# Expert blocks that add their rows into one sum per token, and a last stage divided anew between the engines

**Trace summary.** The page is one execution under the profiler, slowest core; times in us unless marked ns, Lnnn a source line. Parts: engine busy times, 40 slices in busy tenths (PEclk is TensorE's granted clock), DMA queues, the critical chain, the costliest instruction groups (busy, mean ns, idle before and its releaser), DMA issues.

```text
span 1454.9 us, 19370 instructions
## 1 busy us (share of the span) xinstructions
PE 1308.5 (90%) x6536; PEld 1039.0 (71%) x6536; DVE 904.5 (62%) x1359; ACT 689.3 (47%) x1087; POOL 106.9 (7%) x86
## 2 busy tenths in 40 slices
PE   4899999999997888989989945999999999999962
PEld 2579888888874556778878844777777777777720
DVE  5521111111016666666678867999999999999848
ACT  3521111211216677750021113888888888888722
POOL 0000000000000000000000000111111111111064
PEclk9899999999998999999999976999999999999986
DMA  9321112223329631004453386789942565196163
GB/s 360 125 87 35 59 31 56 87 80 108 101 80 372 244 122 59 2 30 130 124 182 125 130 316 229 293 294 398 388 188 89 191 248 207 67 390 220 43 239 121
DMA packets 115069, 241.97 MB, mean 166 GB/s; under 512 B 15892, under 2 KB 45332, under 8 KB 112968
## 3 DMA queue, kind: packets, MB, share of 16 engines
q1 hardware_dynamic: 98568, 196.06, 37.9%
q0 software_dynamic: 6192, 22.55, 4.5%
q10 hardware_dynamic: 10256, 22.64, 4.0%
HBM read 198.16 MB, written 43.06 MB: 166 GB/s over the span
## 4 chain that ended last, share of the span: by engine, by line
PE 83%; DVE 10%; DMA 3%; issue 2%; ACT 1%; SPq 0%; DVEq 0%; POOL 0%; POOLq 0%; ACTq 0%
PE ps L1417 19%; PE ps L1419 19%; PE ps L1418 19%; PE ps L1687 4%; PE ps L1688 3%; PE ps L1691 3%; PE ps L1500 3%; DMA A<-in_ada_w_dram 2%; PE ps L1565 2%; PE ps L1525 2%; PE ps L1380 1%; DVE hh L1328 1%; PE ps L1485 1%; PE ps L1551 1%; PE ps L1677 1%
## 5 line engine op out<-in xcount | busy, mean ns | idle before, releaser
L1309 DVE TENSOR_TENSOR RL<-EXP,RH 128x1024 fp32r<-128x1024 f32 x312 | 367.5, 1219 | 11.0 <-ACT RH L843 8.6
L843 ACT CAST RH<-EXP 128x1024 fp32r x312 | 325.2, 1051 | 78.4 <-PE ps L1691 39.7
L961 DVE TENSOR_TENSOR WL<-WR,WH 128x2048 fp32r<-128x2048 f32 x20 | 45.8, 2291 | 238.6 <-ACT WH L709 238.6
L1417 PE MATMUL ps<-hTh,WH 128*128 128x512 f32 x480 | 188.0, 392 | 1.4 <-DVE hTl L976 1.4
L1418 PE MATMUL ps<-hTh,WL 128*128 128x512 f32 x480 | 187.6, 391 | 0.0
L1419 PE MATMUL ps<-hTl,WH 128*128 128x512 f32 x480 | 187.5, 391 | 0.0
L1417 PE MATMUL ps<-RH,xTh 128*128 128x512 f32 x416 | 162.6, 391 | 4.3 <-DVE RL L1309 4.3
L1419 PE MATMUL ps<-RL,xTh 128*128 128x512 f32 x416 | 162.5, 391 | 0.0
L1418 PE MATMUL ps<-RH,xTl 128*128 128x512 f32 x416 | 162.3, 390 | 0.0
L1417 PEld LDWEIGHTS ps<-hTh,WH 128*128 128x128 f32 x480 | 90.6, 189 | 21.0 <-issue 2.4
L1419 PEld LDWEIGHTS ps<-hTl,WH 128*128 128x128 f32 x480 | 90.6, 189 | 19.1
(11 more groups left out here) (296 smaller groups left out, 2219.2 us busy)
## 6 DMA issues: line engine op xcount, KB each, us to landing
EXP<-in_exp_w_dram SPq DMA_DIRECT2D x45, 2048.0 KB, 11.4
A<-in_ada_w_dram SPq DMA_DIRECT2D x8, 2048.0 KB, 14.1
WR<-in_w_in_dram SPq DMA_DIRECT2D x14, 1024.0 KB, 5.6
expert_rows<-ysb ACTq DMA_DIRECT2D x26, 512.0 KB, 4.5
gates<-gst ACTq DMA_DIRECT2D x32, 256.0 KB, 2.0
A<-in_ada_w_dram SPq DMA_DIRECT2D x8, 1024.0 KB, 11.7
expert_rows<-zero1k SPq DMA_DIRECT2D x4, 2048.0 KB, 18.9
gin<-gates SPq DMA_DIRECT2D x32, 256.0 KB, 2.9
```

The lines of the kernel that those rows point to most:

```text
L843: nc.scalar.copy(RH[ch % 4][:, :], EXP[:, bass.ds(off + ch * 1024, 1024)]).then_inc(chunk_hi, 1)
L961: v.tensor_tensor(WL[ci % 2][:, :], WR[ci % 2][:, :], WH[ci % 2][:, :].bitcast(F32), ALU.subtract).then_inc(w_lo, 1)
L1309: v.tensor_tensor(RL[ch % 4][:, :], EXP[:, bass.ds(off + ch * 1024, 1024)], RH[ch % 4][:, :].bitcast(F32), ALU.subtract).then_inc(chunk_lo, 1)
L1417: mm(out_, lh, rh, start=first, stop=False)
```

**Old kernel.**

| | before |
|---|---|
| median of 3 runs | 1453.61 us (1451.84 to 1457.63) |
| the profiled execution, its own time | 1457.03 us |
| its span | 1454.9 us |
| busy in the span: PE, DVE, ACT, POOL | 90%, 62%, 47%, 7% |
| one block of the loop (from one chain piece of the hidden product, 928.48, to the next, 947.04, and to 965.61) | 18.57 us |
| busy from 1200 to 1300 us: PE, DVE, ACT | 97.79, 91.19, 82.15 us |
| last product of the last block ends | about 1383.1 us |
| VectorE's first instruction of the last stage | 1400.62 us |
| GpSimd's bias addition, 128x1024 | 2.34 to 3.44 us |
| store of a result tile, from issue to landing | 2.6 us |
| granted TensorE clock, 1383 to 1400, 1400 to 1418, 1418 to 1455 | 0.70, 1.00, 0.65 |

**Task.**

```python
# route: 16 experts, the best of 4 groups, top 2 inside; w = the two scores divided by their sum
tok_buf = jnp.full((P,), T, jnp.int32).at[dest].set(flat_tok[order])
w_buf = jnp.zeros((P,), jnp.float32).at[dest].set(flat_w[order])
xb = h_pad[tok_buf].reshape(NB, MOE_BLOCK, D)
def expert_block(args):
    xblk, e = args
    return (jax.nn.silu(xblk @ w1[e]) * (xblk @ w3[e])) @ w2[e]
yb = lax.map(expert_block, (xb, blk_e)).reshape(P, D)
y = jnp.zeros((T + 1, D), h.dtype).at[tok_buf].add(yb * w_buf[:, None].astype(h.dtype))
...
x = layer_norm(ALPHA * x + gate * y, ln_g[l, 1], ln_b[l, 1])
# layer_norm(r, g, b) = (r - mean) * rsqrt(mean((r - mean)**2) + 1e-5) * g + b; ALPHA = 2 ** 0.25
```

**Change tried.** The buffer in memory now has one row for each token (and 128 rows for the padding) and is zeroed ahead. Each block's rows are multiplied by their weight as ScalarE evicts them, and an indirect DMA of GpSimd adds them to the rows of their tokens. The weights and tokens of a block's rows come from a second one-hot product, whose right side GpSimd makes; the residual is multiplied by ALPHA before it is put aside. In the last stage plain loads bring the sums and the residual; VectorE applies the gate, adds the residual with a running sum, and centres; ScalarE takes the squares' sum and the root; TensorE multiplies by a diagonal of reciprocal roots and adds the bias row, held as a high and a low part; ScalarE evicts. The hidden tile is written over the sigmoid's.

```diff
...
-        y_d = nc.dram_tensor("expert_rows", [MAXBLK * P, D], F32)
+        y_d = nc.dram_tensor("expert_sums", [S + P, D], F32)
...
-                sp.dma_start(y_d[16 * P:MAXBLK * P, q * 256:(q + 1) * 256].rearrange("(a p) n -> p a n", p=P),
-                             zero1k[:, :].unsqueeze(1).to_broadcast([P, 16, 256])).then_inc(y_zero, 16)
+                sp.dma_start(y_d[:, q * 256:(q + 1) * 256].rearrange("(a p) n -> p a n", p=P),
+                             zero1k[:, :].unsqueeze(1).to_broadcast([P, NT + 1, 256])).then_inc(y_zero, 16)
...
-            sp.wait_ge(x2_out, 16 * NT)
-            for n_, src in enumerate((mod_d[10:12, :], ln_g[0, 1], ln_b[0, 1])):
-                row(comb_row(nturn, NT + n_), src, rowB_in)
-            x2r = EXP[:, bass.ds((nturn % NSLOT) * SLOT, NT * D)].rearrange("p (t d) -> p t d", t=NT)
-            sp.dma_start(x2r, x2_d.ap().rearrange("(t p) d -> p t d", p=P)).then_inc(x2_in, 16)
+            for n_, src in enumerate((mod_d[10:12, :], ln_g[0, 1])):
+                row(comb_row(nturn, 9 + n_), src, rowB_in)
+            nblk = sp.value_load(nblk_i[0:1, 0:1], min_val=16, max_val=31)
+            wait_reg(y_out, nblk * 16)
             for t in range(NT):
-                sp.wait_ge(*((comb_out, t + 1) if t < NT - 1 else (comb_last, 1)))
-                sp.dma_start(out.rearrange("a (t p) d -> t p (a d)", p=P)[t], r2[:, t % 4, :]).then_inc(res_out[t % 4], 16)
+                sp.dma_start(r2[:, t, :], y_d[t * P:(t + 1) * P, :]).then_inc(r_in[t], 16)
+                sp.dma_start(xr2[:, t, :], x2_d[t * P:(t + 1) * P, :]).then_inc(r_in[t], 16)
+            for t in range(NT):
+                sp.wait_ge(comb_out, t + 1)
+                sp.dma_start(out.rearrange("a (t p) d -> t p (a d)", p=P)[t], r2[:, t, :]).then_inc(res_out[t % 4], 16)
...
+            pool.wait_ge(wt_ok, 1)
+            nc.gpsimd.tensor_tensor(Bw[:, :, :, :], bsel[:, :, :].unsqueeze(2).to_broadcast([P, 16, 3, MAXBLK]),
+                                    wtri[:, :, :].bitcast(F32).unsqueeze(3).to_broadcast([P, 16, 3, MAXBLK]), ALU.mult).then_inc(bw_ok, 1)
+            pool.wait_ge(gathered, 16)
+            nc.gpsimd.tensor_copy(idx_c[:, 0:1], idx_u[:, 1:2]).then_inc(idx_ok, 1)
+            pool.wait_ge(idx_ok, 2)
+            pool.wait_ge(xg_tr, 2)
+            gather(1)
+
+            pool.wait_ge(y_a, 1)
+            nc.gpsimd.tensor_tensor(wcol[:, :], w96[:, 0, :], w96[:, 1, :], ALU.add).then_inc(wpool, 1)
+            nc.gpsimd.tensor_scalar(idx_f[:, :], w96[:, 2, :], padrow[:, 1:2], padrow[:, 0:1], ALU.mult, ALU.add).then_inc(wpool, 1)
+            pool.wait_ge(wpool, 2)
+            nc.gpsimd.tensor_copy(w96[:, 0, :], idx_u[:, :]).then_inc(wpool, 1)
+            pool.wait_ge(wpool, 3)
+            nc.gpsimd.tensor_tensor(idx_f[:, :], idx_f[:, :], w96[:, 0, :], ALU.add).then_inc(wpool, 1)
+            pool.wait_ge(wpool, 4)
+            nc.gpsimd.tensor_copy(idx_s[:, :], idx_f[:, :]).then_inc(wpool, 1)
+            pool.wait_ge(wpool, 5)
+            pool.wait_ge(x2_out, 16 * NT)
+            pool.wait_ge(y_zero, 64)
+
+            def scatter():
+                nc.gpsimd.indirect_dma_start(
+                    out=y_d.ap(), out_offset=bass.IndirectOffsetOnAxis(ap=idx_sc[:, 0:1], axis=0), in_=ysb[:, :], in_offset=None,
+                    compute_op=ALU.add).then_inc(y_out, 16)
+
+            def add_rows(c, first=False):
+
+                pool.wait_ge(gathered, c * 16 + 32)
+                nc.gpsimd.tensor_copy(idx_c[:, 0:1], idx_u[:, c + 2:c + 3] if first else idx_u[:, bass.ds(c + 2, 1)]).then_inc(idx_ok, 1)
+                pool.wait_ge(idx_ok, c + 3)
+                pool.wait_ge(xg_tr, c * 2 + 4)
+                if not first:
+                    pool.sem_inc(pool_go, 1)
+                gather(c + 2)
+                if not first:
+                    pool.wait_ge(y_out, c * 16)
+                nc.gpsimd.tensor_copy(w_c[:, :], wcol[:, c:c + 1] if first else wcol[:, bass.ds(c, 1)]).then_inc(w_ok, 1)
+                pool.wait_ge(y_a, c + 2)
+                nc.gpsimd.tensor_copy(idx_sc[:, :], idx_s[:, c:c + 1] if first else idx_s[:, bass.ds(c, 1)]).then_inc(wpool, 1)
+                pool.wait_ge(wpool, c + 6)
+                if not first:
+                    pool.sem_inc(pool_go, 1)
+                scatter()
+
+            add_rows(0, first=True)
+            last = pool.value_load(nblk_i[0:1, 1:2], min_val=15, max_val=30)
+            with pool.Fori(1, last) as c:
+                add_rows(c)
+
+            pool.wait_ge(y_out, last * 16)
+            nc.gpsimd.tensor_copy(w_c[:, :], wcol[:, bass.ds(last, 1)]).then_inc(w_ok, 1)
+            nc.gpsimd.tensor_copy(idx_sc[:, :], idx_s[:, bass.ds(last, 1)]).then_inc(wpool, 1)
+            pool.wait_ge(wpool, last + 6)
+            pool.wait_ge(y_a, last + 2)
+            pool.wait_ge(gathered, last * 16 + 32)
             pool.sem_inc(pool_go, 1)
-
-            def rows_of(t):
-                for k in range(2):
-                    nc.gpsimd.indirect_dma_start(
-                        out=yg[:, t % 4, k, :], out_offset=None, in_=y_d.ap(),
-                        in_offset=bass.IndirectOffsetOnAxis(ap=slot_u[:, k, t:t + 1], axis=0)
-                    ).then_inc(comb_in[t % 4], 16)
-
-            nturn = pool.value_load(nturn_i[0:1, 0:1], min_val=NSLOT, max_val=NE)
-            for t in range(4):
-                rows_of(t)
-            for t in range(NT):
-                if t + 4 < NT:
-                    pool.wait_ge(comb_mm, t + 1)
-                    rows_of(t + 4)
-                if t >= 1:
-
-                    pool.wait_ge(comb_norm, t)
-                    R = r2[:, (t - 1) % 4, :]
-                    nc.gpsimd.tensor_tensor(R, R, comb_row(nturn, NT + 2), ALU.add).then_inc(comb_out, 1)
+            scatter()
...
+                act.wait_ge(post_v, POST * t + 14)
+                nc.scalar.activation(X2[:, t, :], X2[:, t, :], ACT.Copy, scale=ALPHA).then_inc(x2_scaled, 1)
...
-                act.wait_ge(y_out, b * 16 + 16)
-                nc.scalar.copy(ysb[:, :], bank(5, BANK, 2)).then_inc(y_a, 1)
-
-            def y_send(b):
-
-                act.wait_ge(y_a, b + 2)
-                act.dma_start(y_d[b * P:(b + 1) * P, :] if isinstance(b, int) else y_d[bass.ds(b * P, P), :], ysb[:, :]
-                              ).then_inc(y_out, 16)
+                act.wait_ge(w_ok, b + 1)
+                nc.scalar.activation(ysb[:, :], bank(5, BANK, 2), ACT.Copy, scale=w_c[:, 0:1]).then_inc(y_a, 1)
...
+                    if ch == 1 and first:
+                        act.wait_ge(idx_mm, 2)
+                        nc.scalar.copy(w96[:, :, :].rearrange("p a b -> p (a b)"), bank(5, 3 * MAXBLK)).then_inc(y_a, 1)
...
             y_take(nblk - 1)
-            y_send(nblk - 1)
+            nc.scalar.activation(warm[:, 2:3], ident[:, 0:1], ACT.Sqrt)
             act.wait_ge(xT_lo, nblk + 1)
+            act.wait_ge(y_a, nblk + 1)
+            act.dma_start(lnb[:, :], bass.AP(ln_b.tensor, ln_b[0, 1].offset, [[0, 1], [1, D]])).then_inc(lnb_in, 16)
+            act.wait_ge(lnb_in, 16)
+            nc.scalar.copy(lnbh[:, :], lnb[:, :]).then_inc(lnb_hi, 1)
+            act.wait_ge(eps_set, 1)
+
+            def diagonal(t):
+                act.wait_ge(comb_rs2, t + 1)
+                if t >= 2:
+                    act.wait_ge(comb_mm, t - 1)
+                nc.scalar.activation(diag[:, t % 2, :], ident[:, :], ACT.Copy, scale=rstd[:, t:t + 1]).then_inc(diag_ok, 1)
+
+            def result(t):
+                act.wait_ge(comb_mm, t + 1)
+                nc.scalar.copy(r2[:, t, :], bank(2 * (t % 4), BANK, 2)).then_inc(comb_out, 1)
 
             for t in range(NT):
-                nc.scalar.activation(wdiag[0][:, t, :], ident[:, :], ACT.Copy, scale=wk[:, 0, t:t + 1]).then_inc(comb_w, 1)
-            act.wait_ge(y_out, nblk * 16 + 16)
-            for t in range(NT):
-                nc.scalar.activation(wdiag[1][:, t, :], ident[:, :], ACT.Copy, scale=wk[:, 1, t:t + 1]).then_inc(comb_w, 1)
-
-            for t in range(NT):
-                act.wait_ge(comb, COMB * t + 6)
-                nc.scalar.activation(rstd[:, t:t + 1], rstd[:, t:t + 1], ACT.Sqrt).then_inc(comb_rs, 1)
-                act.wait_ge(comb, COMB * t + 8)
-                nc.scalar.activation(r2[:, t % 4, :], r2[:, t % 4, :], ACT.Copy, scale=rstd[:, t:t + 1]).then_inc(comb_norm, 1)
+                act.wait_ge(comb, 4 * t + 3)
+                if t >= 1:
+                    act.wait_ge(squared, t)
+                nc.scalar.activation(sqj[:, :], xr2[:, t, :], ACT.Square, bias=nmt[:, t:t + 1], accum_out=mv[:, t, 1:2]).then_inc(squared, 1)
+                act.wait_ge(squared, t + 1)
+                nc.scalar.activation(rstd[:, t:t + 1], mv[:, t, 1:2], ACT.Sqrt, bias=eps1[:, :], scale=1.0 / D).then_inc(comb_rs, 1)
+                if t >= 1:
+                    diagonal(t - 1)
+                if t >= 2:
+                    result(t - 2)
```

(153 more changed lines are left out.)

**Estimate beforehand.** TensorE was taken to pace the block loop and VectorE to set the end. The terms 5 + 13 - 4.5 - 2 = 11.5 us saved gave 1442 us, 8 times in 10 between 1433 and 1450.

**Outcome.** Change in run time: +0.73%.

| | before | changed |
|---|---|---|
| median (7 runs each) | 1454.42 us (1451.18 to 1459.08) | 1465.69 us (1463.38 to 1470.68) |
| ratio, 95% interval | | 1.0073 (1.0055 to 1.0091) |
| the profiled execution, its own time / its span | 1457.03 / 1454.9 us | 1470.68 / 1468.8 us |

The change made the kernel 0.73% slower, 11.3 us by the medians; 1442 us, 0.8% faster, had been forecast. The last stage is slower, not faster, and the way into the block loop is longer.

A forecast was written before the change was run, and what follows sets the result against it.

The forecast's parts named there:

- TensorE's work per tile, about 2.6 us, is hidden as long as the clock stays up: Last stage: four fp32 records of 0.43 us at full clock and four short ones per tile, hidden, clock permitting.
- VectorE starts 5 us earlier: After the last expert product: VectorE starts its first tile at about 1395.5 instead of 1400.6, 5 us earlier.
- The adding store was given 6 us: After the last eviction: the adding store goes out at about 1385.5 and takes 6 us, little more than the gather.
- A tile of VectorE falls from 5.85 to about 4.25 us, 13 us in all: Last stage: the statistics leave VectorE, 5.85 us a tile becomes about 4.25; eight tiles save 13 us.
- 4.5 us are given back behind the last tile: End of kernel: statistics' end, diagonal, products and eviction take about 7 us instead of about 2.5, giving back 4.5.
- the three terms above: Last block to end: VectorE's start 5 us earlier, eight tiles saving 13 us, 4.5 us given back behind the last.
- The entry of the block loop costs about 2 us: Ahead of the loop: VectorE instructions, a larger GpSimd product and 16 narrow matmuls for the weight table, about 2 us.
- The block loop keeps its period: Block loop: TensorE sets the pace at 18.57 us a block; no change of the period expected.
- The strongest rival that was named: Block loop: each of 26 blocks waits 1 us more for the adding store, about 1468 us; slower by over 0.5%: 0.08.

**Why the prediction was wrong.**

The main cause of the measured outcome is TensorE's clock in the last stage. The new bias products contract one row. With them in the mix, and 22 us without work ahead of the stage, the granted clock stayed at 0.50 for 50 us, though TensorE was busy in 34.00 of the last 34.00 us; a tile took 6.31 us of TensorE, and TensorE set the end instead of VectorE. With the same bias products made over 128 rows ("full rows" below), and nothing else changed, the kernel took 1443.31 us instead of 1466.03, and 1454.35 for the kernel before beside it; the clock was at 1.00 some 4 us into the stage. With the bias products left out it took 1442.24 us. With the one-row products kept and TensorE given work in the idle time ahead of the stage, one execution held the clock and took 1443.54 us; five others took 1459.15 to 1463.04 us.

Step by step:

- *The step that failed: TensorE's work per tile, about 2.6 us, is hidden as long as the clock stays up.* The condition was written down and then taken as met. It had two grounds against it in the profile of before: the clock was 0.70 and 0.65 on either side of the busy stretch, and the forecast's own sum left TensorE without work from 1383 to past 1395 us (22 us it was). At 0.50 the tile is 6.31 us, over VectorE's 3.97. The step priced no case with the low clock, though two float32 and four short products at half speed come to twice 2.6, 5.2 us, above the 4.25 given to VectorE; and the records at half speed show 2.01 + 0.72 + 0.43 us for half a tile, more than even that. The 2.6 us were also too small for one-row products: where the clock was at 1.00 a tile took 3.4 us with them and 2.65 with full rows. That alone would have stayed hidden under VectorE's 3.97. From the last block's gate product to the end of the span full rows took 63.37 us where the changed kernel took 84.15, 20.8 us less; with the one-row products and the clock held at 1.00 it was 64.6, so nearly all of it is the clock.
- *VectorE starts 5 us earlier.* Right: from the last block's gate product to VectorE's first tile 20.8 us (1405.30 less 1384.49) instead of 25.2 (1400.62 less 1375.41), 4.4 us. The adding store was given 6 us and took 6.11 in the last stage, where the plain one had taken 2.63.
- *A tile of VectorE falls from 5.85 to about 4.25 us, 13 us in all.* The direction was right and the saving a little low: 3.97 us, 15 us in all. It was simply not what set the end.
- *4.5 us are given back behind the last tile.* Right: with full rows 10.4 us lie between the end of VectorE's last centring (1434.17) and the end of the span (1444.6), before the change 5.9 (1449.04 to 1454.9). From the last block's gate product to the end it is 16.1 us less than before (79.49 less 63.37); the three terms above forecast 13.5. The mechanism on VectorE and the stores was sound.
- *The entry of the block loop costs about 2 us.* Too small: 4.6 and 5.3 us in two profiles (from the first gather to the first block's gate product 27.70 and 28.40 us, 23.15 before the change). The 16 narrow products that make the weight table took 3.29 us at clock 0.50 on the chain, behind the transposes; beside them VectorE's routing tables came late, as an instruction of 0.28 us ended only with GpSimd's table product of 2.79 us. Together they put TensorE's first product of the loop 3.9 us later. The rest, 0.7 and 1.3 us, lies behind it: TensorE's products fell from 0.43 to 0.23 us 4.5 and 5.9 us into the loop instead of 3.2. Signalling ahead of the narrow products that the first expert is there took them off the chain and left 27.24 us.
- *The block loop keeps its period.* Right: 465.9 us for 25 blocks against 465.6, with the adding store landing after 7.0 us in the median, inside an 18.6 us block. The strongest rival that was named, blocks that wait for the store, did not happen.

With the full rows the kernel took 1443.31 us and 1442 us had been forecast; that shows how much hung on the one condition. The terms then add up: there the entry is 4.4 us longer than before the change and the part from the last block's gate product on 16.1 us shorter, 11.7 us in all, and the medians differ by 11.0.

The Trainium skill, "TensorE: Matmul & The Clock Gate", section "What's actually happening", says that the gate follows how busy TensorE has been recently, and that activity releases it. The recovery of the kernel before and of the one with full rows agrees; the changed kernel, at 0.50 with records in 34.00 of 34.00 us, does not, if busy is taken as the profile counts it, and there the measurement decides.

**What to carry to other kernels.**

A matmul over one row looks as busy in a profile as one over 128. Here it was no cheaper (a tile with one-row bias products took 3.4 us of TensorE at full clock, with full rows 2.65), and after an idle time the engine stayed at half speed with it. So a bias row folded into a matmul had better be spread over all rows (here 1/128 of it in each), which costs the same columns. When an engine is taken off the critical path by giving its work to TensorE, price TensorE at 1.2 GHz too wherever it comes in from idle, and ask which engine would then set the end. And look at what a GpSimd instruction put "beside" a chain of small VectorE instructions does to them: here one of 0.28 us ended only with it, 3.30 us after its start.

**What the runs showed of the hardware.**

- The clock can stay low under full load: 0.50 for 50 us with 36% of the stage's chain in one-row products (0.72 + 0.43 us of each 3.16) and the rest float32 products over 128 rows. How few rows are too few was not tried, nor whether the rows or the longer spacing of these products matter.
- The level at the start matters: with the same one-row products a stage entered at 1.00 stayed there throughout once (1443.54 us) and lost it after some 14 us in another execution (1454.10 us), until TensorE's work ended 28 us later. Entered at 0.50 it stayed there in three profiles of three.
- VectorE's 0.28 us `TENSOR_SCALAR` on 32 columns took 3.30 us beside a GpSimd product of 2.79 us. The Trainium skill, "SBUF — State Buffer", section "SBUF: two separate sides", says that the two engines share a pair of ports by an exclusive lock, which the one that starts first holds for its whole instruction. The end times, 894.29 and 894.25, agree with a wait for GpSimd; the recorded starts, 890.99 for VectorE and 891.46 for GpSimd, do not show GpSimd first, so how the wait came about stays open.
- An indirect DMA that adds 128 rows of 4 KB in memory took 5.87 to 6.36 us to land behind the last block (seven profiles) and 7.0 us in the median in the block loop, and slowed no block. The transfers beside it took longer: the expert loads landed after 13.1 us in the median instead of 11.3, the gathers after 6.8 instead of 5.6.
